# An encoder layer with gathered experts: pieces of other tiles three gather slots apart, and the second tile's attention ahead of the first gather

## The chip, the cores and the metric

One core of one Trainium2 chip runs the whole layer in one program. The metric is the time of the program on the device in microseconds (us), the median of several runs.

## What is computed

One layer of a bidirectional encoder on 512 tokens of width 1024, all in float32. Token mixing has two head groups that read the same normalised input: four heads of latent attention with a rotary part (MLA) and four heads of gated linear attention in chunks of 64 tokens, forward and backward (GLA). Channel mixing (PEER) takes, for each token and each of 8 heads, 16 of 16384 single-neuron experts by product keys. The core of it:

```python
o_mla = block_attention(q_mla, k_mla, v_mla)          # 4 heads, blocks of 128 queries
o_gla = rmsnorm(o_f + o_b, g_gla_norm) * silu(r)      # both scan directions
x = x + gt1 * rmsnorm(concat([o_mla, o_gla]) @ w_out, g_post_mix)
h = rmsnorm(x, g_pre_ffn) * (1.0 + sc2) + sh2
qry = (h @ w_peer_q).reshape(P, 8, 256)
v1, i1 = top_k(qry[..., :128] @ sub_keys_1.T, 16)     # and v2, i2 with sub_keys_2
top_s, pos = top_k(v1[..., :, None] + v2[..., None, :], 16)
eidx = cand_i[pos]                                    # 16 experts per token and head
a = einsum('phkd,pd->phk', expert_u[eidx], h)
w = softmax(top_s) * gelu(a)
y = einsum('phk,phkd->pd', w, expert_v[eidx])
x = x + gt2 * rmsnorm(y, g_post_ffn)
```

## The kernel before

The 512 tokens are four tiles of 128 (`NT`). The first part computes modulation, projections, GLA states and the attention of tile 0. The second part is a stream of 512 gathers: 32 units (a unit is one tile and one head, `n = tile * 8 + head`) of 16 slots each, and slot `m = 16 n + g`. A slot serves 64 tokens twice: 128 rows, each with `expert_u` and `expert_v` side by side (8 KB), are fetched by one indirect DMA of POOL (L548, 1 MB) into a ring buffer.

In a slot, four engines work in a chain. DVE: `dot` (L1629), the product of the rows with the tokens. ACT: `weigh`, Gelu (L763), times gate (L767), onto a diagonal (L774). PE: `expert` (L1215), the diagonal times the `expert_v` half of the buffer, summed in PSUM. POOL: the next gather into that buffer, after a wait for `rows_summed`. The ring has 7 buffers up to slot 100; further ones join at slots 100, 101, 144 and 224 (`JOINS`, `O_SLOTS`).

Each engine runs a list of its own in program order; semaphores join them. What is not the slot's own work is laid between the slots by hand, per slot number, in every engine's list:
- Attention of tiles 1 to 3, in bursts of two heads: `scores` (L992), `rope_scores` (L998), `turn_probs` (L1006), `values` (L1014) on PE; `row_max` (L1454), `normalise_probs` (L1459) on DVE; `softmax` (L676), `copy_probT` (L681), `copy_values` (L686) on ACT. `burst_step` gives the burst and the step of a slot; a burst takes 10 slots, and most steps follow their source by one slot. Heads 4 and 5 (tile 1) begin ahead of slot 0.
- Out-projection of tiles 1 to 3, `project_out` (L1123), one step of 16 per slot from `OUT_FROM`; then `square_y`, `norm_y`, `square_x`, `norm_x`, `transpose_h2` (L1131), `copy_h2T`.
- The PEER queries: `query_tile0` (L1149) for tile 0, one head per unit, and `query_rest` (L1163) for the others from slot 82; `unit_scores` (L1178).
- The choice of the 16 experts: `topk_stage` 0 to 12 on DVE (L1560 to L1602), `spread_idx` and `spread_gates` on PE (L1185), `take_idx` (L1606), `finish_gates`, `take_gates` on DVE, `exp_top` on ACT (L756).

Ahead of slot 0 stand, for tile 0: `gla_output` (its last matmuls L1101), `square_gla` (L717), `mix_heads` (L1514 to L1521), `transpose_mix` (L1108), `copy_mixT` (L710), `project_out(0)`, the norms (L726 to L734 on ACT, L1526 to L1540 on DVE), `transpose_h2(0)`, `copy_h2T(0)` (L740), `query_tile0(0)`, `copy_early` (L746), `unit_scores(0)`, the 13 stages of top-k, `spread_idx(0)`, `take_idx(0)`. SP issues the loads (query weights L406 and L418, `w_out` L409, x L421) and the copies that put h2 of a tile twice over (`copy_beside`, `copy_away`).

## Time and profile before

| | |
|---|---|
| median of 3 runs | 1683.51 us (1683.21 to 1684.45) |
| the profiled execution | 1681.68 us |
| its span | 1679.9 us |
| busy PE / DVE / ACT / POOL | 72% / 69% / 42% / 37% |
| DMA | 608.94 MB, mean 362 GB/s |
| chain that ended last | DMA 45%, PE 22%, DVE 18%, ACT 11%, issue 3%, POOL 1% |
| L1215 PE expert products | 702.8 us busy in 2048 records |
| L1629 DVE dots | 626.4 us busy, 1226 ns each |
| L548 gathers | 512, median 22.0 us from issue to landing |

The costliest rows of the page are those of the slot's own work. A busy share over the whole span says little here, since the parts before and within the stream have different limits; the slices and windows tell them apart. The profile's line numbers are those of the code above.

### The profile page before, as it was taken

What the parts mean: (1) busy time and instruction counts of PE and PEld (TensorE: products, weight loads), DVE (VectorE), ACT (ScalarE), POOL (GpSimd) and SP (SyncE); (2) the same over time, 40 slices, a digit from 0 to 9 for tenths busy, and PEclk for the clock granted to TensorE, in tenths of its full rate; (3) what the DMA queues carried; (4) which work ended last, traced back from release to release, by engine and by line L of the source; (5) the groups of instructions that cost most, each with busy time, mean ns of one, the idle gap of its engine ahead of it and who ended that gap; (6) DMA issues with size and microseconds to landing.
All of it is one profiled execution on the core that took longest, in us unless ns stands there. A gap on an engine that the chain in (4) does not pass through costs nothing.

```text
span 1679.9 us, 15743 instructions
## 1 busy us (share of the span) xinstructions
PE 1217.0 (72%) x4608; PEld 438.6 (26%) x4608; DVE 1155.5 (69%) x2633; ACT 704.3 (42%) x1973; POOL 615.4 (37%) x578
## 2 busy tenths in 40 slices
PE   6999986786988766677777766567667666566575
PEld 3665556332332211122222111111111111111110
DVE  6898536666666666676666677777777777777754
ACT  4435412445555433354444434444444444444443
POOL 1542301232333343444343444344544434334330
PEclk9999998798999899999999678876776777777766
DMA  9960123997899999999999999999999999999994
GB/s 348 356 240 26 51 101 110 379 361 290 321 355 396 390 390 405 416 426 427 426 426 426 427 427 427 426 427 427 426 427 427 426 426 426 427 426 427 427 427 179
DMA packets 90374, 608.94 MB, mean 362 GB/s; under 512 B 10384, under 2 KB 10640, under 8 KB 21296
## 3 DMA queue, kind: packets, MB, share of 16 engines
q0 software_dynamic: 74880, 545.29, 78.7%
q1 hardware_dynamic: 15408, 62.65, 10.2%
q8 instruction: 36, 0.59, 0.1%
q14 instruction: 50, 0.41, 0.1%
HBM read 600.04 MB, written 2.10 MB: 358 GB/s over the span
## 4 chain that ended last, share of the span: by engine, by line
DMA 45%; PE 22%; DVE 18%; ACT 11%; issue 3%; POOL 1%; ACTq 0%; DVEq 0%; SPq 0%; POOLq 0%
DMA arena<-in_uv,arena 44%; PE ps L1215 9%; DVE arena L1629 6%; DVE arena L1314 3%; PE ps L1123 2%; ACT L763 2%; ACT arena L774 2%; PE ps L880 2%; ACT arena L767 2%; ACT L756 2%; PE ps L1149 1%; PE ps L1178 1%; ACT arena L763 1%; PE ps L992 1%; PE ps L1014 1%
## 5 line engine op out<-in xcount | busy, mean ns | idle before, releaser
L1215 PE MATMUL ps<-arena 128*64 128x512 f32 x2048 | 702.8, 774 | 408.2 <-ACT arena L774 407.3
L548 POOL DMA_INDIRECT arena<-in_uv,arena x512 | 546.4, 1067 | 902.2 <-PE ps L1215 785.2
L1629 DVE CUSTOM_DVE_ANT_0 arena<-arena 128x1024 f32<-128x1024 f32 x512 | 626.4, 1226 | 248.5 <-DMA arena<-in_uv,arena 240.5
L763 ACT ACTIVATE arena<-arena 128x1 f32<-128x1 f32 x512 | 103.5, 202 | 681.2 <-DVE arena L1629 680.7
L1215 PEld LDWEIGHTS ps<-arena 128*64 128x64 f32 x2048 | 119.0, 159 | 854.2 <-ACT arena L774 818.6
L774 ACT ACTIVATE arena<-arena 128x64 f32<-128x64 f32 x512 | 178.0, 348 | 48.9 <-ACT arena L767 2.2
L767 ACT ACTIVATE arena<-arena 128x1 f32<-128x1 f32 x512 | 150.7, 294 | 18.6
L1163 PE MATMUL ps<-arena 128*128 128x384 f32 x256 | 120.8, 555 | 0.0
L1123 PE MATMUL ps<-arena 128*128 128x512 f32 x128 | 69.3, 643 | 2.0 <-ACT arena L710 2.0
L1560 DVE MAX8 arena<-ps 128x8 f32<-128x128 f32 x32 | 9.6, 299 | 88.7 <-PE ps L1178 88.7
L1314 DVE CUSTOM_DVE_ANT_0 arena<-arena 128x1024 f32<-128x1024 f32 x48 | 69.0, 1492 | 2.0 <-DMA arena<-in_ada 1.7
L1163 PEld LDWEIGHTS ps<-arena 128*128 128x128 f32 x256 | 39.6, 195 | 93.7 <-issue 93.5
L501 POOL TENSOR_TENSOR wlo<-arena,whi 128x1024 fp32r<-128x1024 f32 x14 | 39.2, 2797 | 57.3 <-ACT whi L596 57.1
L763 ACT ACT_TABLE_LOAD x45 | 57.7, 1283 | 4.2 <-DVE arena L1629 3.3
L1149 PE MATMUL ps<-arena 128*128 128x128 f32 x256 | 47.5, 331 | 4.2 <-issue 3.0
L1149 PEld LDWEIGHTS ps<-arena 128*128 128x128 f32 x256 | 38.5, 226 | 42.9 <-issue 41.4
L1185 PEld LDWEIGHTS ps<-arena 128*64 128x64 f32 x512 | 29.3, 162 | 52.9 <-issue 45.2
L1629 DVE DVE_READ_ACCUMULATOR2_ANT arena<- 128x1 f32 x512 | 42.1, 82 | 0.0
L756 ACT ACT_TABLE_LOAD x31 | 39.8, 1283 | 0.5
L1178 PEld LDWEIGHTS ps<-arena 128*128 128x128 f32 x128 | 24.9, 274 | 39.0 <-issue 38.3
L1178 PE MATMUL ps<-arena 128*128 128x128 f32 x128 | 33.2, 403 | 0.5 <-ACT arena L746 0.5
L1606 DVE CAST arena<-ps 128x16 uint32<-128x16 f32 x32 | 5.6, 173 | 38.4 <-PE ps L1185 38.4
(225 smaller groups left out, 1233.3 us busy)
## 6 DMA issues: line engine op xcount, KB each, us to landing
arena<-in_ada SPq DMA_DIRECT2D x16, 1024.0 KB, 5.8
arena<-in_wpq SPq DMA_DIRECT2D x32, 512.0 KB, 7.5
arena<-in_win SPq DMA_DIRECT2D x18, 512.0 KB, 7.5
arena<-in_ada POOLq DMA_DIRECT2D x8, 1024.0 KB, 9.2
arena<-in_uv,arena POOLq DMA_INDIRECT x512, 22.0
arena<-in_wout SPq DMA_DIRECT2D x1, 4096.0 KB, 13.5
arena<-in_x SPq DMA_DIRECT2D x7, 512.0 KB, 8.9
arena<-arena SPq DMA_DIRECT2D x14, 256.0 KB, 13.6
```

Source lines behind the costliest of these rows:

```text
L548: g.indirect_dma_start(ring[slot], None, uv_d, bass.IndirectOffsetOnAxis(ap=eidx[:, n % 4, c, j:j + 1], axis=0),).then_inc(rows_in[slot], 16)
L756: tell(a.activation(etop[:, n % 4], tops[:, n % 4], ACT.Exp, bias=nmx[:, n % 4:n % 4 + 1], accum_out=tsum[:, n % 4:n % 4 + 1]), topk_exp)
L763: tell(a.activation(agelu[:, n % 4, j, c:c + 1], adot[:, n % 4, j, c:c + 1], ACT.Gelu), gelu_done)
L767: tell(a.activation(wexp[:, n % 4, j, c:c + 1], agelu[:, n % 4, j, c:c + 1], ACT.Copy, scale=gates[:, n % 4, j, c:c + 1]), weight_done)
L774: tell(a.activation(dg[:, m % 4], fold, ACT.Copy, scale=wexp[:, n % 4, j, c:c + 1]), diag_ready)
L1123: last = mm(ps[:, out_banks(t) + half], mixT[:, k, t * P:(t + 1) * P], wout[:, k, half * 512:(half + 1) * 512], start=(k == 0), stop=(k == ...
L1149: last = mm(ps[:, 6, (2 + half) * P:(3 + half) * P], w[:, k], h2T[:, k, 0:P], start=(k == 0), stop=(k == KD - 1), skip_group_check=True)
L1163: last = mm(ps[:, 4 + half, 0:SEQ - P], wq_half[half][:, k], h2T[:, k, P:], start=(k == 0), stop=(k == KD - 1), skip_group_check=True)
L1178: last = mm(ps[:, 6, half * P:(half + 1) * P], q, keys[:, half], start=True, stop=True)
L1215: last = mm(ps[half * HALF:(half + 1) * HALF, 2 * (t % 2) + c], dg[:, m % 4], rows[:, D + half * 512:D + (half + 1) * 512], start=(n % PH ...
L1314: tell(v.tensor_tensor_reduce(out=ada[:, n % 4, j], in0=ada[:, n % 4, j], in1=cact, scale=1.0, scalar=0.0, op0=ALU.mult, op1=ALU.add, accu ...
L1629: v.tensor_tensor_reduce(out=rows, in0=rows, in1=twice[t][:, c], scale=1.0, scalar=0.0, op0=ALU.mult, op1=ALU.add, accum_out=adot[:, n % 4 ...
```

## The change

What it does, in the order of the engines' lists:

- **Slots of the pieces.** A burst of two heads takes 14 slots (`BURST_FROM`); its pieces on the next engine come about three slots after their source: scores 0, rope 1, row_max and softmax 4, normalise and turn 7, copies 9 and 10, values 11, copies 13. Four bursts lie in the stream (slots 0 to 55), not five and a part of one. `take_idx`, `take_gates` and the stages of top-k come at slots 3, 9 and 7 to 15 of a unit (before: 0, 8 and 5 to 15); `finish` goes from 13 to 15, `square_sums` from 8 to 4.
- **Out-projection** of tile 1 lies at two of three slots from slot 2, of tiles 2 and 3 at 39 to 54 and 57 to 72. `query_rest` starts at slot 87.
- **Attention of tile 1** (heads 4 to 7) is complete before slot 0, in four PSUM banks.
- **Way to the first gather.** `project_out(0)` does the attention half of the features before the mix, the GLA half after it. `gla_output(1)` comes after y of tile 0, `gla_output(2)` and `(3)` after `unit_scores(0)`, and `mix_heads(2)`, `(3)` after `take_idx(0)`. h2T of tile 0 is copied half by ACT, half by DVE. Six stages of the second top-k come before slot 0, seven in slots 0 to 3; `query_tile0(2)` moves from before slot 0 to slots 0 to 3.
- **Memory and loads.** `state` moves out of the top-k's area, into x tiles and `O_DIAG`, `gsq` becomes one buffer (so `square_gla` waits for the tile before), `onehot` and `gmix` move. Three buffers of query weights replace four first ones and two later ones (`wq_home`); three weights are loaded early, the next two after `copy_beside(0)`. The ring's first buffer waits for `og_done`, the fifth for `mix_ready`.

The core of the diff (uses of renamed buffers and banks are left out):

```diff
-BURSTS = 6
-OUT_FROM = {1: 12, 2: 38, 3: 54}
-QUERIES_FROM = 82
+BURST_FROM = {2: 0, 3: 14, 4: 28, 5: 42}
+OUT_AT = {1: [2 + 3 * i // 2 for i in range(16)], 2: [39 + i for i in range(16)], 3: [57 + i for i in range(16)]}
+QUERY_AT = [[87 + i // 2 if h == 0 else 80 + 16 * h + i for i in range(16)] for h in range(PH)]
...
             sp.wait_ge(kd_done, 4)
-            for h in range(2):
-                for half in range(2):
-                    sp.dma_start(wq_first[h][half], wpq_d[h, half]).then_inc(first_in[h], 16)
+            sp.wait_ge(qdec_ready, 8)
+            for i in range(3):
+                load_query(i)
             sp.wait_ge(ds_done, 4)
             sp.wait_ge(o_done, 4)
             sp.dma_start(wout, wout_d).then_inc(wout_in, 16)
...
+                if t == 0:
+                    sp.wait_ge(o_done, 8)
...
-            load_query(4)
-            load_query(5)
             copy_beside(0)
-            sp.wait_ge(query_done, 1)
+            for i in range(3, 5):
+                load_query(i)
+            sp.wait_ge(og_done, NT)
             reload_x(1)
-            for i in range(6, 14):
+            for i in range(5, 14):
...
+                        pool.wait_ge(og_done, NT)
+                    elif slot == 4:
                         pool.wait_ge(mix_ready, NT)
-                    elif slot == 6:
-                        pool.wait_ge(query_done, 4)
...
-                half, k = i // KD, i % KD
+                half, k = (i // 4 % 2, i % 4 + 4 * (i // 8)) if t == 0 else (i // KD, i % KD)
...
+            for n in range(4, 8):
+                softmax(n)
             square_gla(0)
             root_gla(0)
+            copy_mixT(0)
+            for n in range(4, 8):
+                copy_probT(n)
+            square_y(0)
+            for n in range(4, 8):
+                copy_values(n)
+            square_x(0)
             square_gla(1)
             root_gla(1)
-            copy_mixT(0)
+            copy_h2T(0)
+            copy_early(0)
             copy_mixT(1)
-            square_y(0)
             square_gla(2)
             root_gla(2)
-            square_x(0)
             square_gla(3)
             root_gla(3)
             copy_mixT(2)
             copy_mixT(3)
-            copy_h2T(0)
-            softmax(4)
-            softmax(5)
-            copy_early(0)
             copy_early(1)
             exp_top(0)
-            copy_probT(4)
-            copy_probT(5)
-            copy_early(2)
-            copy_values(4)
-            copy_values(5)
             for n in range(UNITS):
...
-                    if g == 1 and 0 < n <= TILE0_QUERIES:
+                    if n == 0 and g == 5 or g == 2 and 0 < n <= TILE0_QUERIES:
                         copy_early(n + 2)
-                    if g == 3 and n + 1 < UNITS:
+                    if g == (2 if n else 4) and n + 1 < UNITS:
                         exp_top(n + 1)
-                    if g == 8 and n and n % PH == 0:
+                    if g == 4 and n and n % PH == 0:
                         square_sums(n // PH - 1)
-                    if g == 11 and n and n % PH == 0:
+                    if g == 13 and n and n % PH == 0:
...
+                if step == 0:
+                    scores(n)
+                elif step == 1:
+                    rope_scores(n)
+                elif step == 7:
+                    turn_probs(n)
+                    turn_probs(n + 1)
+                elif step == 11:
+                    values(n)
+                    values(n + 1)
                 for t in range(1, NT):
-                    if 0 <= m - OUT_FROM[t] < 2 * KD:
-                        project_out(t, m - OUT_FROM[t])
-                    elif m == OUT_FROM[t] + 23:
+                    if m in OUT_AT[t]:
+                        project_out(t, OUT_AT[t].index(m))
+                    elif m == OUT_AT[t][-1] + 11:
                         transpose_h2(t)
+                for h in range(PH):
+                    for i in range(2 * KD):
+                        if m == QUERY_AT[h][i]:
+                            query_rest(h, i)
 
             pe.wait_ge(zeros2, 24)
             pe.wait_ge(att_ready, 8)
             gla_output(0)
-            gla_output(1)
-            transpose_mix(0)
             for i in range(KD):
                 project_out(0, i)
-            transpose_mix(1)
+            transpose_mix(0)
+            for n in range(4, 8):
+                turn_probs(n)
             for i in range(KD, 2 * KD):
                 project_out(0, i)
-            gla_output(2)
-            gla_output(3)
-            transpose_mix(2)
-            transpose_mix(3)
+            for n in range(4, 8):
+                values(n)
+            gla_output(1)
             transpose_h2(0)
             for i in range(2 * KD):
                 query_tile0(0, i)
             unit_scores(0)
+            transpose_mix(1)
+            gla_output(2)
+            gla_output(3)
+            spread_idx(0)
+            transpose_mix(2)
             for i in range(2 * KD):
                 query_tile0(1, i)
-            spread_idx(0)
+            transpose_mix(3)
             unit_scores(1)
             spread_gates(0)
-            turn_probs(4)
-            turn_probs(5)
-            for i in range(2 * KD):
-                query_tile0(2, i)
-            values(4)
-            values(5)
             for n in range(UNITS):
-                if n + 1 < UNITS:
-                    spread_idx(n + 1)
                 for g in range(GATHERS):
                     m = n * GATHERS + g
+                    if g == (0 if n else 4) and n + 1 < UNITS:
+                        spread_idx(n + 1)
                     expert(n, g)
-                    if g == 4 and n + 2 < UNITS:
+                    if g == (4 if n else 6) and n + 2 < UNITS:
                         unit_scores(n + 2)
-                    if g == 6 and n + 1 < UNITS:
+                    if g == (6 if n else 8) and n + 1 < UNITS:
                         spread_gates(n + 1)
-                    if g == 10 and n and n % PH == 0:
+                    if g == 11 and n and n % PH == 0:
                         sum_squares(n // PH - 1)
-                    if g >= 8 and n < TILE0_QUERIES:
-                        query_tile0(n + 3, 2 * (g - 8))
-                        query_tile0(n + 3, 2 * (g - 8) + 1)
+                    if n == 0 and g < 4:
+                        for i in range(4):
+                            query_tile0(2, 4 * g + i)
+                    if n == 0 and g >= 12:
+                        for i in range(4):
+                            query_tile0(3, 4 * (g - 12) + i)
+                    if 0 < n < TILE0_QUERIES and g >= 9:
+                        for i in range(16 * (g - 9) // 7, 16 * (g - 8) // 7):
+                            query_tile0(n + 3, i)
                     token_mixing(m)
-                    i = m - QUERIES_FROM
-                    if 0 <= i < 16 * PH:
-                        query_rest(i // 16, i % 16)
...
+                if step == 4:
+                    row_max(n)
+                    row_max(n + 1)
+                elif step == 7:
+                    normalise_probs(n)
+                    normalise_probs(n + 1)
                 for t in range(1, NT):
-                    if m == OUT_FROM[t] + 18:
+                    after = m - OUT_AT[t][-1]
+                    if after == 6:
                         norm_y(t)
-                    elif m == OUT_FROM[t] + 21:
+                    elif after == 10:
                         norm_x(t)
 
+            for n in range(4, 8):
+                row_max(n)
             mix_heads(0)
+            for n in range(4, 8):
+                normalise_probs(n)
+            dve.wait_ge(bc_evac, 8)
+            norm_y(0)
+            norm_x(0)
             mix_heads(1)
-            dve.wait_ge(bc_evac, 8)
-            row_max(4)
-            row_max(5)
+            dve.wait_ge(h2T_done, 1)
+            tell(v.tensor_copy(h2T[:, 4:8, 0:P], ps[:, out_banks(0) + 1].rearrange("p (d q) -> p d q", d=4)), h2T_evac)
+            for k in range(STAGES):
+                topk_stage(0, k)
+            take_idx(0)
+            mix_heads(2)
+            mix_heads(3)
             link(v.tensor_tensor(fold, ident[:, 0:HALF], ident[:, HALF:P], ALU.add))
             link(v.tensor_copy(both[:, 1], fold), fold_ready)
-            norm_y(0)
-            mix_heads(2)
-            norm_x(0)
-            mix_heads(3)
-            for k in range(STAGES):
-                topk_stage(0, k)
-            normalise_probs(4)
-            take_idx(0)
-            normalise_probs(5)
+            for k in range(3):
+                topk_stage(1, k)
             finish_gates(0)
+            for k in range(3, 6):
+                topk_stage(1, k)
             take_gates(0)
-            for k in range(STAGES):
-                topk_stage(1, k)
             for n in range(UNITS):
                 for g in range(GATHERS):
                     dot(n, g)
                     if n + 1 < UNITS:
-                        if g == 0:
+                        if g == (3 if n else 7):
                             take_idx(n + 1)
-                        if g == 4:
+                        if g == (5 if n else 7):
                             finish_gates(n + 1)
-                        if g == 8:
+                        if g == (9 if n else 11):
                             take_gates(n + 1)
-                    if n + 2 < UNITS and g >= 5:
-                        for k in (g - 5,) if g < 13 else {13: (8, 9), 14: (10,), 15: (11, 12)}[g]:
+                    if n == 0 and g < 4:
+                        for k in {0: (6, 7), 1: (8, 9), 2: (10,), 3: (11, 12)}[g]:
+                            topk_stage(1, k)
+                    if n == 0 and g >= 9:
+                        for k in {9: (0,), 10: (1,), 11: (2, 3), 12: (4, 5), 13: (6, 7), 14: (8, 9, 10), 15: (11, 12)}[g]:
+                            topk_stage(2, k)
+                    if 0 < n < UNITS - 2 and g >= 7:
+                        for k in (g - 7,) if g < 13 else {13: (6, 7), 14: (8, 9), 15: (10, 11, 12)}[g]:
                             topk_stage(n + 2, k)
-                    if n and n % PH == 0 and g == 13:
+                    if n and n % PH == 0 and g == 15:
                         finish(n // PH - 1)
                     token_mixing(n * GATHERS + g)
```

## Rows read from the trace of the kernel before

**Rows 1.** The page's 40 equal slices of the span: DMA share in tenths, GB/s.

```profile
DMA  9960123997899999999999999999999999999994
GB/s 348 356 240 26 51 101 110 379 361 290 321 355 396 390 390 405 416 426 427 426 426 426 427 427 427 426 427 427 426 427 427 426 426 426 427 426 427 427 427 179
```

**Rows 2.** Windows: stretch, length, busy (x) of PE, PEld, DVE, ACT, POOL, clock, share, GB/s.

```profile
310.00:470.00 160.00, 131.05 (x559) 55.10 (x560) 104.03 (x258) 83.14 (x221) 47.61 (x47) 0.89 0.88 331
470.00:700.00 230.00, 169.20 (x614) 53.62 (x614) 148.96 (x359) 98.92 (x281) 87.84 (x80) 0.93 1.01 390
910.00:1610.00 700.00, 450.39 (x1490) 105.02 (x1490) 509.23 (x1240) 297.32 (x930) 303.45 (x283) 0.74 1.01 427
```

**Rows 3.** Waits from 301 to 700 us: us in total, times, longest.

```profile
POOL arena L548 <- PE ps L1215: 261.7, 120, 7.2
PE ps L1215 <- ACT arena L774: 91.1, 65, 4.7
DVE arena L1606 <- PE ps L1185: 23.6, 7, 7.6
DVE arena L1454 <- PE ps L998: 16.5, 4, 6.8
```

**Rows 4.** Timeline of DVE (L1454) and PE (L1215) in slots 0 to 4.

```profile
299.15 1.97 PE L1215 MATMUL ps<-arena 128*64 128x512 f32 x4 [1.86 <-ACT arena L774]
307.24 0.69 DVE L1454 TENSOR_REDUCE arena<-ps 128x1 f32<-128x512 f32 x1 [6.84 <-PE ps L998]
311.30 1.08 PE L1215 MATMUL ps<-arena 128*64 128x512 f32 x4 [3.08 <-ACT arena L774]
316.62 1.98 PE L1215 MATMUL ps<-arena 128*64 128x512 f32 x4 [4.25 <-ACT arena L774]
```

**Rows 5.** Timeline ahead of the first gather: start, us, engine, line, what it waited for.

```profile
219.43 0.46 PE L1089 MATMUL ps<-arena 128*128 128x128 f32 x2 [3.01 <-DVE arena L1485]
229.35 0.69 DVE L1521 TENSOR_TENSOR arena<-arena 128x512 f32<-128x512 f32 x1
242.53 7.03 PE L1123 MATMUL ps<-arena 128*128 128x512 f32 x16
...
259.56 1.23 DVE L1540 TENSOR_TENSOR arena<-arena 128x1024 f32<-128x1024 f32 x1
...
264.12 1.57 PE L1131 MATMUL ps<-arena 128*128 128x128 f32 x8
266.86 5.94 PE L1149 MATMUL ps<-arena 128*128 128x128 f32 x32 [1.17 <-ACT arena L740]
276.42 3.81 PE L1149 MATMUL ps<-arena 128*128 128x128 f32 x32 [2.43 <-issue]
```

**Rows 6.** Timeline of DVE: top-k of unit 0, first and last, and the first dot.

```profile
274.09 0.30 DVE L1560 MAX8 arena<-ps 128x8 f32<-128x128 f32 x1 [10.52 <-PE ps L1178]
...
283.99 0.17 DVE L1600 SCALAR_TENSOR_TENSOR arena<-arena 128x16 f32<-128x16 f32 x1
...
296.81 1.21 DVE L1629 CUSTOM_DVE_ANT_0 arena<-arena 128x1024 f32<-128x1024 f32 x1
```

**Rows 7.** Timeline of POOL: the first gather and the eighth.

```profile
285.75 1.01 POOL L548 DMA_INDIRECT arena<-in_uv,arena  x1 [91.36 <-DVE arena L1606]
...
301.40 0.94 POOL L548 DMA_INDIRECT arena<-in_uv,arena  x1 [7.15 <-PE ps L1215]
```

**Rows 8.** Timeline of SP: the query weights that follow the first six.

```profile
292.35 171.69 SPq L418 DMA_DIRECT2D arena<-in_wpq  x8
```

**Rows 9.** Timeline of PE at the high clock, 325 to 340 us.

```profile
325.71 1.16 PE L1014 MATMUL ps<-arena 128*128 128x128 f32 x8
326.80 1.08 PE L1215 MATMUL ps<-arena 128*64 128x512 f32 x4
...
332.55 1.88 PE L992 MATMUL ps<-arena 128*128 128x512 f32 x4
...
336.01 1.13 PE L998 MATMUL ps<-arena 64*128 64x512 f32 x4
```

More of the change, by code:

```diff
@@ L105 @@
 JOINS = (0,) * 7 + (100, 100, PH * TOPK + TOPK, 14 * TOPK)
-O_STATE = O_TAB
-O_GMIX = O_STATE + 4 * 896
+O_STATE = [O_X + D + 896 * i for i in range(3)] + [O_DIAG]
+O_PAD = O_BC + 3 * D + 512
 O_TOPK = O_TAB
@@ L230, in build @@
         ring = [at(o, 2 * D) for o in O_SLOTS]
-        wq_half = [at(O_WQ + half * D, KD, P) for half in range(2)]
-        wq_first = [[at(O_X + 3 * D, KD, P), at(O_DECAYED + D, KD, P)], [at(O_X + D, KD, P), at(O_X + 2 * D, KD, P)]]
+        wq = [at(o, KD, P) for o in (O_WQ, O_WQ + D, O_DECAYED + D)]
         q_early = at(O_QT, 3, 2, P)
@@ L307, in build @@
         h2_ready, h2T_done, h2T_evac = sem("h2_ready"), sem("h2T_done"), sem("h2T_evac")
-        wq_in = [sem(f"wq_in{half}") for half in range(2)]
-        first_in = [sem(f"first_in{h}") for h in range(2)]
+        wq_in = [sem(f"wq_in{b}") for b in range(3)]
         query_done, early_evac, half_evac = sem("query_done"), sem("early_evac"), sem("half_evac")
@@ L738, in copy_h2T @@
                 act.wait_ge(h2T_done, t + 1)
-                for j in range(2):
+                for j in range(2 if t else 1):
                     tell(a.activation(h2T[:, 4 * j:4 * j + 4, t * P:(t + 1) * P],
@@ L1079, in _ @@
             chunk_scores(1)
-            scores(4)
-            rope_scores(4)
+            for n in (4, 6):
+                scores(n)
+                rope_scores(n)
             def gla_output(t):
@@ L1162, in query_rest @@
                         pe.wait_ge(half_evac, 2 * (h - 1) + half + 1)
-                last = mm(ps[:, 4 + half, 0:SEQ - P], wq_half[half][:, k], h2T[:, k, P:],
+                last = mm(ps[:, 4 + half, 0:SEQ - P], wq[b][:, k], h2T[:, k, P:],
                           start=(k == 0), stop=(k == KD - 1), skip_group_check=True)
```

157 lines of the change are left out of this document (76 added, 81 removed).

## The prediction, made before the changed kernel was run

> **What bounds the kernel now.** I read the slices of the page first, then stages by windows, then the waits, then single rows. The slices show three lives of the kernel: a part without gathers (about 285 us), a part in which the DMA engines are nearly but not quite full, and a long part at 426 to 427 GB/s [rows 1]. The windows put numbers to them [rows 2]. From 910 to 1610 us POOL issues 283 gathers in 700 us, 2.47 us each, at a DMA share of 1.01: that part is bounded by the bytes of the gathers, and nothing that the change does on PE, DVE or ACT can be seen there unless it gets slower than 2.46 us a slot. From 310 to 470 us it is different: 47 gathers in 160 us, 3.4 us each, 331 GB/s. From 470 us on the share is again 1.01; the lower 390 GB/s there goes with the copies of h2 and x (14 of 256 KB, 16 of 128 KB on the page), which both kernels make.
>
> So time can be won in two places only: the start of the first gather, and the stretch from 310 to 470 us. What the second place costs today: (427 - 331) / 427 x 160 us = 36 us of DMA time by bytes, or (1.01 - 0.88) x 160 = 21 us by the share; I work with 36 and keep 21 as the low end.
>
> Who makes the stretch slow is in its waits [rows 3]. POOL waits for PE's expert product (the ring has only seven buffers before slot 100), PE waits for ACT's diagonal, and DVE waits for PE's position scores. The last is the lever. At slot 2 DVE stands 6.84 us in front of `row_max`, because `rope_scores` was queued on PE only at slot 1, behind an expert product that itself had to wait for DVE and ACT; behind that wait stand the dots of the next slots, and then PE has nothing to do for 3.08 and then 4.25 us [rows 4]. Each engine's piece was placed one slot after its source, and PE runs two to three slots behind DVE, so DVE has to stop.
>
> **The start, step by step.** Times are those of the profiled execution.
> - Up to the first `gla_output` nothing changes but `scores(6)` with its rope part, which PE does while DVE masks: 1.9 + 1.1 us after 216.4, done by 219.5, hidden by the mask that PE waits for anyway until 219.43 [rows 5]. The four `row_max` and four softmax (0.85 us each) lie beside `gla_output(0)`. The first token tile's GLA output is complete at 226.1 in both.
> - Before, PE does `gla_output(1)`, waits for the mix, then does 16 out-projection steps of tile 0 (two records each), ending at 242.53 + 7.03 = 249.6 [rows 5]. After, half the steps (the attention half of the features) start at once at 226.1, warm by then: 6.9 us, to 233. The mix is ready at 230.0 [rows 5], so its transpose costs 0.6 us, four `turn_probs` 2.2 us, then the other half 7 us: y of tile 0 at about 242.6, 7 us earlier.
> - `norm_y`, `norm_x` and their squares: before, 249.6 to 260.8 with the mixes of tiles 2 and 3 between them [rows 5]. After, they follow each other alone: square and root 1.5, two passes of 1.3 and 1.2, square 1.5, two passes: 8.7 us, to 251.3. Values of heads 4 to 7 (3.7 us) and `gla_output(1)` (4.9 us) lie under it on PE, 242.5 to 251.1: no cost, but with no cover left.
> - Transpose of h2 about 1 us on a warm PE (1.57 before), the copies now on two engines; but `mix_heads(1)` stands ahead of DVE's copy (to 254.6, then 0.7): h2T at 255.4, against 266.8. Queries of head 0: between 3.81 and 5.94 us by the two rows of L1149 [rows 5]; I take 5, since PE idles 3 us before. With copy and scores DVE starts top-k at 262.3, against 274.09. The top-k takes 10.1 us (274.09 to 284.16) [rows 6]: found at 272.4.
> - PE's `transpose_mix(1)`, `gla_output(2)`, `gla_output(3)` lie under the top-k, 0.6 + 4.9 + 4.9 us from 262.1, and end at 272.5. This is a near tie with `found`. Spread, cast, issue take 1.6 us as before: **first gather at 274.1 against 285.75 [rows 7], 11.7 us earlier** (11 to 13 by the bounds of the queries; 5 us of PE late there would cost 5, as PE has no cover left). The mixes of tiles 2 and 3, which the fifth buffer needs, end at 278.6; the fifth issue falls at 279.1. No stall.
> - The first dot needs more now: queries of head 1, their scores, three stages of the second top-k, `finish_gates`, three stages, `take_gates`. I add it up to 288.7, against 296.81 [rows 6], 8 us earlier. The eighth gather follows the first expert product, 4.6 us after the first dot before (296.81 to 301.40), so at 293.3. Seven gathers (17.2 us), the reload of x 1 and one query weight keep the DMA engines busy from 275 until about 294.5: no hole.
> - SP's queue: before, six query weights and x 1 are issued ahead of the first gather, the next weights at 292.35 [rows 8]; after, five, and x 1 moves to `og_done` 4 at 272.5, so half a megabyte of weights and half of x join the stream: 1.2 us each, **2.4 us back**. The waits added are all met early: SP's for `qdec_ready` ahead of the first weights (and of `w_out`, issued at 211.6, behind them) is long past by then, its `o_done` 8 ahead of the copies falls at 246, before h2 at 251; only DVE's for `h2T_done` has top-k behind it, and top-k could not start sooner. The third copy beside tile 0 still waits for the first two (7 us), well before the first dot.
>
> **The stretch after it.** A slot costs DMA 2.46 us for its gather plus two weights of 1.2 us in 16 slots, 2.61 in all. On PE, at full clock, start to start [rows 9]: expert 1.01, scores 1.8, rope 1.1, values 1.1 and 0.9, a step of the out-projection 0.9, a head's queries 3.9, the small matmuls 1.5 in 16 slots. Counted over slots 0 to 63, before: 64 x 1.01 + 5 bursts x 5.7 + 42 out steps x 0.86 + 4 query heads x 3.85 + 6 for the small ones + 2 for transposes = 153 us, 2.38 a slot. (The window says 131.05 / 47 = 2.79 at a clock of 0.89, which is 2.48: near enough.) After: 4 bursts, 39 steps, 5 heads: 148 us, 2.31 a slot. So **PE is the second bound, only just below DMA**: at the clock of 0.89 it needs 2.60 us a slot if it never idles. Before, PE was busy 82% of the stretch; the order with three slots between pieces takes away the stops of DVE in front of `row_max` and `take_idx` (16.5 and 23.6 us of waiting [rows 3]), which is what starves ACT and then PE. I take 88% busy, halfway between the old share and 94%: 2.31 / (0.89 x 0.88) = 2.95 us a slot, 0.34 lost on each of some 58 slots (as many as had gone out by 470 us), 20 us lost where 36 are lost now. **Gain 16 us**. At the old 82%: 3.16, 32 us lost, gain 4. If all waits vanish, PE's 2.60 hides behind DMA's 2.61 and the whole 36 come back. ACT's table loads (1.28 us each, two for every softmax) stay, less one pair.
>
> In slots 0 to 3 the work is thickest: four query steps each and topk(1)'s last stages on DVE. Unit 0 (slots 0 to 15) needs of PE 16.2 + 5.8 + 1.1 + 1.8 + 10 steps 8.6 + two heads 7.7 + 1.5 = 43 us, of DVE 16 dots 19.7 + top-k 5.4 and 10.1 + attention and casts 3.7 = 39, of DMA 39.3 + three weights 3.7 = 43. Most of the 20 us will be lost there.
>
> From slot 100 the ring has 8 to 11 buffers. DVE's slots 13 to 15 of a unit now hold 7 stages (2.0, 0.9 and 2.6 us beside dots of 1.23), 9.2 us where DMA gives 7.4; 1.8 us late once in 16 slots is inside the ring's slack (11 x 2.46 us less about 10 for landing, dot, diagonal, product and issue). Cost nothing; without that cover 1.8 x 28 units = 50 us. The later `take_idx` (slot 3) is still ahead of the gather that needs it (slot 5 with 11 buffers). The tail is the same.
>
> **Sum.** 1679.9 - 11.7 + 2.4 - 16 = 1654.6 of span. The medians of the runs are 3.6 us above the span (1683.5 against 1679.9; the profiled execution itself took 1681.7): **1658.2 us**.
>
> **Rivals.**
> - *The loss stays.* PE, not the waits, sets the stretch: its 2.31 us a slot at a clock of 0.75 (the window from 910 us on has 0.74) is 3.08, 27 us lost, and any idle time adds to it. With the gain of the start alone, 11.7 - 2.4 = 9.3 us, the end is 1674; with 27 us lost, 1665; I put it at 1671. For it: unit 0 fills three engines at once. Against: PE's waits for ACT in the rows. 22%.
> - *The loss nearly vanishes.* 5 us lost: 1683.5 - 9.3 - 31 = 1643. For it: from 470 us on the stream is full although PE still had out-projection. 13%.
> - *The start does not move*, because the heads 4 to 7 fill just the holes that PE's path had: the forecast without the 11.7, 1670. Against: every step of the sum above. It falls in the range of the first rival, 5%.
> - *Slower: PE falls to the low clock in slots 0 to 63.* A thinner spread work leaves PE short idle pieces everywhere; an expert product takes 1.97 us at the low clock, 1.2 GHz, and 1.08 at the high one, 2.4 GHz [rows 4]. At a mean clock of 0.6 the 2.31 us become 3.85, (3.85 - 2.61) x 58 = 72 us lost: 1683.5 - 9.3 + 36 = 1710. It decides where the loss passes 36 + 9.3 us, which is 3.39 us a slot: from a mean of 0.68 down. Rows of before: 0.89 over the stretch [rows 2]. 5%.
> - *No change*: start and stretch cancel, clock near 0.7. 3%.
>
> On that clock, the Trainium skill (TensorE: Matmul & The Clock Gate, HAM oscillation) says that a PE which waits for data between groups of matmuls falls back to half rate and starts the next group cold. The trace agrees in kind: after PE's waits of 3.08 and 4.25 us stands a product of 1.98 us. By that rule the clock would rise once the long waits go: at 1.0 and 88% busy 2.63 us a slot, 1 us lost, 1639; it is the vanishing loss above with another cause, and lies just outside my range.
>
> **How the numbers follow.** Forecast 52%, at 1658, its own range 1650 to 1665. Range for 8 in 10: 1643 to 1675, which leaves out the slower rival, no change, and the edges of the others. A change under 0.2% (3.4 us) could not be told from none: faster 0.92, same 0.03, slower 0.05.
>
> **What would show it.** First gather at 274 (later: the tie with `gla_output(3)` or the queries); first dot at 289; `row_max` of DVE without a wait of PE's rope scores; more than 52 gathers in the 160 us after 300 us, and a share of 0.95 or more; clock at 0.85 or more there; the long part unchanged at 2.46 us a gather. Wrong if the stretch keeps 331 GB/s, or if the long part's share falls below 1.

## The result, and the profile after

| | before | changed |
|---|---|---|
| median | 1683.36 us (1683.02 to 1684.45, 4 runs) | 1640.8 us (1640.05 to 1643.38, 4 runs) |
| profiled execution, span | 1681.68, 1679.9 us | 1641.28, 1639.5 us |
| ratio | | 0.9749 [0.9732, 0.9766] |

The change makes the kernel 43 us faster (38 us beside the kernel before on another chip, e0 below). I had forecast 1658, a gain of 25 us, with a range down to 1643: the sign and both places were right, the size was not.

First the page's slices of the changed kernel (DMA share, GB/s), which answer to [rows 1]:

```profile
DMA  8961124999999999999999999999999999999994
GB/s 346 359 221 67 39 104 149 384 426 412 422 359 407 383 392 410 426 427 426 427 426 427 427 427 427 427 426 428 427 426 427 427 426 426 427 426 427 427 426 165
```

Then its windows, which answer to [rows 2] (same columns):

```profile
310.00:470.00 160.00, 141.73 (x632) 57.69 (x632) 122.39 (x302) 88.20 (x240) 66.22 (x60) 0.95 1.01 409
470.00:700.00 230.00, 172.09 (x613) 53.62 (x611) 147.24 (x356) 97.56 (x287) 92.26 (x82) 0.92 1.02 401
910.00:1610.00 700.00, 461.42 (x1464) 105.74 (x1464) 496.79 (x1203) 294.55 (x926) 301.07 (x279) 0.71 1.01 427
```

From 310 to 470 us POOL issues 60 gathers where it issued 47, and the share is 1.01 where it was 0.88: the middle of the three lives is gone, and the DMA engines are full almost from the stream's start. The row says 409 GB/s and not 427 because copies from SBUF to SBUF now lie in it: SP issues four of them (h2 of tile 1, `copy_away`) at 439.43 us, where the kernel before issued them at 468.64, and around them the share is full while the bytes are fewer:

```profile
440.00:460.00 20.00, 16.47 (x71) 6.53 (x68) 12.77 (x33) 10.81 (x24) 8.62 (x8) 0.94 1.02 354
```

For the same reason 470 to 700 us has 401 GB/s where it had 390, at a full share in both. The long part is as it was, 427 GB/s, although its clock is a little lower (0.71 against 0.74). The waits from 301 to 700 us, against [rows 3]:

```profile
DVE arena L1648 <- DMA arena<-in_uv,arena: 110.4, 90, 4.1
PE ps L1232 <- ACT arena L788: 75.5, 59, 4.0
DVE arena L1579 <- PE ps L1194: 2.5, 2, 2.0
DVE arena L1473 <- PE ps L1012: 0.9, 2, 0.5
DVE arena L1625 <- PE ps L1201: 0.9, 1, 0.9
```

Two more rows of the kernel before, of the same window:

```profile
DVE arena L1629 <- DMA arena<-in_uv,arena: 61.5, 52, 3.7
DVE arena L1560 <- PE ps L1178: 15.8, 7, 3.7
```

DVE's stops in front of PE's results are gone: 16.5 us before `row_max` (now L1473) are 0.9, 23.6 before `take_idx` (L1625) are 0.9, 15.8 before the first stage of top-k (L1579) are 2.5. In their place DVE waits for gathers, 110.4 us where it was 61.5. The start, in the timelines of PE, POOL and DVE, against [rows 5 to 7]:

```profile
221.88 0.48 PE L1104 MATMUL ps<-arena 128*128 128x128 f32 x2
274.87 1.02 POOL L562 DMA_INDIRECT arena<-in_uv,arena  x1 [77.93 <-DVE arena L1625]
...
290.04 1.23 DVE L1648 CUSTOM_DVE_ANT_0 arena<-arena 128x1024 f32<-128x1024 f32 x1
...
294.65 0.94 POOL L562 DMA_INDIRECT arena<-in_uv,arena  x1 [10.65 <-PE ps L1232]
```

First gather 274.87 (I had 274.1), first dot 290.04 (288.7), eighth gather 294.65 (293.3). The part ahead of the changed code is not equally long in every execution: `gla_output(0)` (L1104, the first row) begins between 218.7 and 221.9 us in the profiles of the kernels below, at 219.43 in the kernel before. So intervals are compared from that row: first gather 66.3 us after it before, 53.0 after; eighth gather 82.0 and 72.8.

### The profile page after: what moved, and what is told of

Read it like the earlier page. It is cut to its first block, busy times and chain, and to the rows that moved or that the text cites. A ratio compares the mean times of both kernels' runs of the same rounds, so it can differ in the third digit from the quotient of the medians.

```text
span 1639.5 us, 15687 instructions
## 1 busy us (share of the span) xinstructions
PE 1218.0 (74%) x4608; PEld 437.5 (27%) x4608; DVE 1148.2 (70%) x2634; ACT 697.4 (43%) x1968; POOL 635.0 (39%) x578
## 3 DMA queue, kind: packets, MB, share of 16 engines
q1 hardware_dynamic: 15408, 62.65, 10.3%
## 4 chain that ended last, share of the span: by engine, by line
DMA 55%; PE 19%; DVE 18%; ACT 4%; issue 3%; POOL 1%; SPq 0%; ACTq 0%; DVEq 0%; POOLq 0%
DMA arena<-in_uv,arena 53%; PE ps L1232 8%; DVE arena L1648 6%; DVE arena L1333 3%; PE ps L1140 2%; PE ps L894 2%; PE ps L1164 1%; ACT arena L788 1%; POOL arena L562 1%; ACT arena L781 1%; DMA arena<-in_wout 1%; PE ps L1028 1%; PE ps L1179 1%; DMA arena<-in_x 1%; ACT arena L777 1%
## 5 line engine op out<-in xcount | busy, mean ns | idle before, releaser
L1232 PE MATMUL ps<-arena 128*64 128x512 f32 x2048 | 716.3, 798 | 372.2 <-ACT arena L788 370.3
L562 POOL DMA_INDIRECT arena<-in_uv,arena x512 | 567.1, 1108 | 839.5 <-PE ps L1232 732.1
L1232 PEld LDWEIGHTS ps<-arena 128*64 128x64 f32 x2048 | 126.1, 163 | 826.2 <-ACT arena L788 766.2
L1140 PE MATMUL ps<-arena 128*128 128x512 f32 x128 | 67.5, 628 | 0.7 <-DMA arena<-in_wout 0.7
L1179 PEld LDWEIGHTS ps<-arena 128*128 128x128 f32 x256 | 41.3, 200 | 96.4 <-issue 94.4
L515 POOL TENSOR_TENSOR wlo<-arena,whi 128x1024 fp32r<-128x1024 f32 x14 | 37.7, 2692 | 53.3 <-ACT whi L610 53.1
L1164 PE MATMUL ps<-arena 128*128 128x128 f32 x256 | 43.9, 318 | 3.0 <-DVE arena L1689 3.0
L1164 PEld LDWEIGHTS ps<-arena 128*128 128x128 f32 x256 | 36.5, 217 | 35.0 <-issue 31.8
L1201 PEld LDWEIGHTS ps<-arena 128*64 128x64 f32 x512 | 27.5, 154 | 51.0 <-DVE arena L1619 23.6
L1194 PEld LDWEIGHTS ps<-arena 128*128 128x128 f32 x128 | 20.8, 232 | 37.2 <-issue 36.6
L894 PE MATMUL ps<-arena 128*128 128x512 f32 x64 | 29.4, 614 | 0.0
L1194 PE MATMUL ps<-arena 128*128 128x128 f32 x128 | 27.8, 350 | 1.6 <-ACT arena L760 1.6
L1201 PE MATMUL ps<-arena 128*64 128x8 f32 x512 | 26.2, 209 | 3.2 <-DVE arena L1633 2.9
```

The costliest lines, as they stand in the source:

```text
L562: g.indirect_dma_start(ring[slot], None, uv_d, bass.IndirectOffsetOnAxis(ap=eidx[:, n % 4, c, j:j + 1], axis=0),).then_inc(rows_in[slot], 16)
L894: last = mm(ps[:, i], w[:, k % 2, i * P:(i + 1) * P], h1T[:, k], start=(k == 0), stop=(k == KD - 1), skip_group_check=True)
L1140: last = mm(ps[:, out_banks(t) + half], mixT[:, k, t * P:(t + 1) * P], wout[:, k, half * 512:(half + 1) * 512], start=(k == 0), stop=(k == ...
L1164: last = mm(ps[:, 6, (2 + half) * P:(3 + half) * P], wq[b][:, k], h2T[:, k, 0:P], start=(k == 0), stop=(k == KD - 1), skip_group_check=True)
L1179: last = mm(ps[:, 4 + half, 0:SEQ - P], wq[b][:, k], h2T[:, k, P:], start=(k == 0), stop=(k == KD - 1), skip_group_check=True)
L1201: last = mm(ps[kk * HALF:(kk + 1) * HALF, 7, c0 + c * PAIRS:c0 + (c + 1) * PAIRS], ident[:, c * HALF:(c + 1) * HALF], table[:, kk * PAIRS: ...
```

## The experiments, and what each showed

Each is an edit of the changed kernel, e7 one of the kernel before. The chips differ a little (the kernel before takes 1683.4 us beside the changed one, 1678.7 to 1681.3 beside the others), so ratios to the kernel before on the same chip are what to compare. e1 to e4 share one chip, e0, e5, e6 and e8 another, e7, e9 and e10 a third, e11 has its own; differences in us between chips are good to a few us only.

| | what | median us | before us | ratio [interval] |
|---|---|---|---|---|
| | changed | 1640.8 | 1683.4 | 0.9749 [0.9732, 0.9766] |
| e0 | changed, another chip | 1641.2 | 1679.5 | 0.9776 [0.9745, 0.9807] |
| e1 | bursts close again | 1656.5 | 1678.7 | 0.9862 [0.9842, 0.9881] |
| e2 | choice close again | 1649.6 | 1678.7 | 0.9816 [0.9795, 0.9837] |
| e3 | both close again | 1663.6 | 1678.7 | 0.9903 [0.9882, 0.9924] |
| e10 | two slots | 1643.6 | 1678.8 | 0.9786 [0.9768, 0.9804] |
| e7 | before, with three slots | 1663.4 | 1678.8 | 0.9911 [0.9894, 0.9928] |
| e5 | more PE work | 1667.3 | 1679.5 | 0.9927 [0.9901, 0.9953] |
| e6 | less PE work | 1641.6 | 1679.5 | 0.9771 [0.9745, 0.9797] |
| e11 | start later | 1650.8 | 1681.3 | 0.9821 [0.9804, 0.9839] |
| e4 | first gather later | 1640.4 | 1678.7 | 0.9768 [0.9748, 0.9787] |
| e9 | `gla_output(1)` early | 1643.4 | 1678.8 | 0.9792 [0.9774, 0.9809] |
| e8 | gates first | 1635.3 | 1679.5 | 0.9738 [0.9711, 0.9765] |

**Is it the distance?** e1 puts the pieces of the bursts back behind their sources, e2 those of the choice of experts, e3 both. DVE's lines stand for the others, whose steps the expectations name.

```diff
-                if step == 4:
+                if step == 2:
                     row_max(n)
                     row_max(n + 1)
-                elif step == 7:
+                elif step == 4:
                     normalise_probs(n)
...
-                        if g == (3 if n else 7):
+                        if g == (0 if n else 7):
                             take_idx(n + 1)
```

> The changed kernel with one part undone: within the stream's bursts of attention each piece is again one or two slots behind its source (rope 1, row_max 2, softmax 3, normalise 4, turns 5 and 6, values 7 and 8), four bursts from the same slots as in the changed kernel, everything else as changed. Theory D (distance): DVE stops in front of row_max again, about 4 us for each of four bursts as in the kernel before (16.5 us in 4 waits), and the stream loses most of it: 1651 to 1657 us. Theory L (load): the stretch got better because one burst and a half left the stream and the out-projection lies thinner; then the distance is worth nothing and the time stays at 1641, within 3 us. Theory C (clock): the gain is PE's higher clock; the time then follows the granted clock of 310 to 470 us, below 0.92 if slower.

> The changed kernel with the other part undone: from unit 1 on take_idx, finish_gates and take_gates stand at slots 0, 4 and 8 again and the top-k stages at 5 to 15 (bursts stay three slots apart). Theory D: the waits in front of take_idx and the first top-k stage come back (23.6 and 15.8 us over 7 units before, of which the units up to slot 64 count): 8 to 12 us slower, 1649 to 1653. Theory L: 1641 within 3 us.

> Both parts undone together: all pieces one slot after their source as before, on the changed start and the changed load of the stream. Theory D: the whole gain of the stretch goes, and only the earlier start (10.9 us) and a little of the load stay: 1662 to 1672, with 310 to 470 us at 350 GB/s or less. Theory L: 1641 to 1646. If it lies between, the two share the gain, and this run says how.

Theory D (distance) holds in all three. e1 costs 15 us against the changed kernel (e0), e2 8, e3 22 by the medians; against e4, which is as fast as the changed kernel and ran on the same chip, 16, 9 and 23. The window of e3 from 310 to 470 us, and its waits from 290 to 690 us:

```profile
310.00:470.00 160.00, 131.45 (x577) 52.72 (x576) 109.36 (x276) 83.47 (x229) 57.34 (x52) 0.93 0.92 353
```

```profile
DVE arena L1650 <- DMA arena<-in_uv,arena: 53.8, 42, 3.6
DVE arena L1627 <- PE ps L1201: 23.4, 7, 6.7
DVE arena L1581 <- PE ps L1194: 22.0, 7, 5.2
DVE arena L1475 <- PE ps L1012: 13.6, 3, 4.9
```

The three waits are back near their old size, and 52 gathers leave in place of 60. The clock is 0.93 with them, against 0.95 without. By my sum that is 2.31 / 0.93 - 2.31 / 0.95 = 0.05 us a slot, an estimate of 3 of the 22 us: the clock is not what the waits take away (theory C falls).

e10 tries the value between:

```diff
-                if step == 4:
+                if step == 3:
                     row_max(n)
...
-                        if g == (3 if n else 7):
+                        if g == (2 if n else 7):
                             take_idx(n + 1)
```

> The changed kernel with pieces two slots after their source where it has three: row_max and softmax at step 3, normalise 5, turns 6, copies 8 and 9, values 9, copy of values 11; take_idx, take_gates and top-k at slots 2, 8 and 6 to 15. The undone version with one slot costs 22 us. If the waits of DVE vanish once the distance covers PE's lag of about two slots: within 3 us of the changed kernel. If each slot of distance counts alike: 8 to 12 us slower.

2 us slower than e0 by the medians, and the intervals of the two ratios overlap: two slots already cover nearly all of PE's lag. Waits of 6.8 and 10.4 us before L1473 and L1579 come back in its trace, with hardly a cost, since the ring covers them.

e7 does that part alone, on the old start and the old load:

```diff
-                    if step == 2:
+                    if step == 4:
                         row_max(n)
                         row_max(n + 1)
-                    elif step == 4:
+                    elif step == 6:
                         normalise_probs(n)
...
-                        if g == 0:
+                        if g == 3:
                             take_idx(n + 1)
```

> One part alone: the kernel before, with its old start, its old load of the stream and its bursts of ten slots, but with DVE's and ACT's pieces further from their sources: row_max and softmax at step 4, normalise 6, turns 7, copies of the transposed probabilities 8, values 9, and take_idx, finish_gates, take_gates, top-k at slots 3, 5, 9, 7 to 15. Theory D (distance): undoing it on the changed kernel cost 22 us of the 42 that the change brings, so alone it brings about 22: 0.987 of the kernel before, 1661 on a chip where that takes 1683; somewhat less, 10 to 20 us, if the tight end of the ten-slot burst (copy, values and copy of values in consecutive slots) or PE's larger load (five bursts) holds it back. Theory L: no gain alone, within 4 us of the kernel before.

15 us alone, where undoing it costs 22. Its window:

```profile
310.00:470.00 160.00, 136.81 (x611) 56.63 (x610) 113.42 (x281) 91.52 (x240) 64.20 (x54) 0.95 0.95 373
```

The share is 0.95 with DVE's stops mostly gone (6.3 us before `row_max`). What is still lost may be due to the fuller load, five bursts in 50 slots in place of four in 56, or to the tight end of the ten-slot burst, where ACT waits 19.0 us for PE's `values` (5.9 in the kernel before). No run takes the two apart.

**Which engine binds the stretch now?** e5 computes one of a slot's two expert products twice in slots 0 to 63, e6 leaves out the k steps 1, 3 and 5 of the out-projection of tiles 1 to 3.

```diff
-                for half in range(2):
+                for half in ((0, 0, 1) if m < 64 else (0, 1)):
                     last = mm(ps[half * HALF:(half + 1) * HALF, 2 * (t % 2) + c], dg[:, m % 4],
...
+                if t and k in (1, 3, 5):
+                    return
                 last = mm(ps[:, out_banks(t) + half], mixT[:, k, t * P:(t + 1) * P],
```

> The changed kernel with the first of the two expert products of each slot computed twice in slots 0 to 63 (half of the tokens of tile 0 get those terms twice): 0.5 us more PE work per slot, 32 us in all. If PE binds the early stream, as my sum had it (2.31 us of work a slot at full clock, close to DMA's 2.61), most of the 32 us comes out at the end: 20 us slower or more, since (2.36 + 0.5) us a slot passes 2.61 by 0.25 to 0.3 even if PE never waits, 16 us, and waits add. If PE has room, because it waits for the diagonals in 75 us of idle time that the added work fills: 0 to 8 us slower.

> The changed kernel without three of eight k steps in the out-projection of tiles 1 to 3 (their outputs are off): 18 steps of 0.86 us, 15 us of PE work taken out of slots 2 to 72. If PE's load still costs time in the stretch (share below 1.01 in some windows), 3 to 6 us faster than the changed kernel. If the DMA engines are full there and nothing else is left to win: same within 2 us.

More costs 26 us, less brings nothing. The added product is dearer than the 0.5 us of my expectation. At the high clock the expert product of a slot takes 1.08 us with two products in the code, in the kernel before [rows 9] as in the changed one, and 1.93 us in e5, so 0.85 us more:

```profile
331.89 1.93 PE L1232 MATMUL ps<-arena 128*64 128x512 f32 x6
```

Windows from 310 to 470 us of e5 and of e6:

```profile
310.00:470.00 160.00, 159.75 (x658) 63.83 (x656) 104.62 (x259) 75.15 (x209) 58.38 (x51) 1.00 0.92 351
```

```profile
310.00:470.00 160.00, 132.01 (x594) 55.11 (x592) 119.22 (x296) 87.94 (x239) 68.02 (x59) 0.91 1.00 403
```

With more work PE is busy 159.75 of 160 us at full clock, 160 / 51 = 3.14 us a gather, and the sum of the prediction says the same, 2.31 + 0.85 = 3.16. That is 0.5 us above DMA's 2.61, for 51 gathers 27 us. So 88% was no ceiling of PE; it is what PE shows when DMA sets the pace. With less work its busy time falls by 10 us and DMA stays full. The changed kernel stands on DMA's side of the edge, by an estimated 0.2 us a slot: 2.31 / 0.95 = 2.43 against 2.61.

**What does the start count, and from which event?** e11 puts unused matmuls ahead of the first query, e4 delays only the first gather, e9 undoes one piece of the shorter way.

```diff
                         pe.wait_ge(o_evac, 5)
+                        for _ in range(12):
+                            mm(ps[:, 6], ident, const[:, 0:512], start=True, stop=True, skip_group_check=True)
...
-            take_idx(0)
             mix_heads(2)
             mix_heads(3)
+            take_idx(0)
...
             gla_output(0)
+            gla_output(1)
             for i in range(KD):
                 project_out(0, i)
...
-            gla_output(1)
             transpose_h2(0)
```

> The changed kernel with 12 unused matmuls of 128x512 ahead of the first query of head 0, and nothing else: by the rows at the high clock 10.3 us more before the first gather, which then comes at about 285, as in the kernel before, with first dot and eighth gather as much later. If the start counts one for one, as my sum took it: 10 us slower than the changed kernel, 0.9835 of the kernel before, with 310 to 470 us as full as in the changed kernel. If the early stream takes up part of a later start: 5 us or less. This prices the shorter way by itself: what is then left between this kernel and the one before (about 27 us) is the stream's order and load alone.

> The changed kernel, but DVE does the mixes of tiles 2 and 3 ahead of take_idx(0), as an order that delays the first gather alone: 5.6 us later, at 280.4, with the first dot where it was (290). If the start of the first gather counts one for one, as my sum took it: 1646.5. If the first dot and the release of the first buffer set the pace (the windows of the changed kernel show a share of 0.91 from 300 to 320 us, a hole of 2 to 4 us), part of the delay falls into that hole: 1643 to 1645. If only the first dot counts: 1641.

> The changed kernel with one piece of the shorter way undone: gla_output(1) stands ahead of the out-projection of tile 0 again, as before, not under the norms: PE reaches y of tile 0 4.9 us later and everything after it moves by about that, first gather at 279 to 280, first dot at 295. If the start counts one for one: 4 to 5 us slower than the changed kernel (0.9775 plus 0.003: 0.9802 of the kernel before). If the start counts for less than its delay: 0 to 2 us.

e11: 9.6 us slower than e0 by the medians, on another chip; by the ratios 8 us against e0 and 12 against the changed kernel. All of the start is 10.3 us later (eighth gather at 304.30, L1104 at 221.24: 83.1 us, against 72.8), the stretch from 320 to 480 us has the same 409 GB/s, and from L1104 to the end of the span it takes 1428.8 us, against 1417.6 in the changed kernel and 1418.7 in e0. That is one for one, within what these spreads allow. e4 tells which event counts. PE's L1104 and POOL's first and eighth gather in e4:

```profile
219.28 0.49 PE L1104 MATMUL ps<-arena 128*128 128x128 f32 x2
277.44 1.01 POOL L562 DMA_INDIRECT arena<-in_uv,arena  x1 [81.77 <-DVE arena L1625]
...
291.58 0.94 POOL L562 DMA_INDIRECT arena<-in_uv,arena  x1 [5.65 <-PE ps L1232]
```

Its first gather comes 5.2 us later from L1104 (58.2 against 53.0), its eighth does not (72.3 against 72.8), and it is not slower beyond the intervals: 0.9768 lies between the two ratios of the changed kernel. The window from 300 to 320 us of e4 shows why the delay is free:

```profile
300.00:320.00 20.00, 20.00 (x105) 8.68 (x104) 16.38 (x45) 11.40 (x35) 11.02 (x10) 1.00 1.01 424
```

The changed kernel has a hole there (341 GB/s, share 0.91): its first seven gathers are nearly through before the eighth may leave. In e4 they start later and fill the hole, and the DMA engines idle ahead of them instead. So in the changed kernel the start is counted from the release of the first buffer, not from the first gather. My expectation for e4 had this as one of three answers; my sum had the other.

e9 came out 2 us slower than e0, with overlapping intervals, where I had 4 to 5 or 0 to 2: it does not decide. Its first and eighth gathers come 3.6 us later from L1104, not 4.9. The out-projection of the changed kernel had to wait 0.72 us for `w_out` after `gla_output(0)`, and in e9 `w_out` is there in time. That its PE now waits 5.16 us for DVE's norms, where the changed one waits 0.24, costs nothing: the norms are the path there in both.

**A better version.** If the release counts, the gates must come sooner.

```diff
+            finish_gates(0)
+            take_gates(0)
-            for k in range(3):
-                topk_stage(1, k)
-            finish_gates(0)
-            for k in range(3, 6):
-                topk_stage(1, k)
-            take_gates(0)
...
-                    if n == 0 and g < 4:
-                        for k in {0: (6, 7), 1: (8, 9), 2: (10,), 3: (11, 12)}[g]:
+                    if n == 0 and g < 5:
+                        for k in {0: (0, 1, 2), 1: (3, 4, 5), 2: (6, 7, 8), 3: (9, 10), 4: (11, 12)}[g]:
...
+            exp_top(0)
             copy_mixT(2)
             copy_mixT(3)
             copy_early(1)
-            exp_top(0)
...
+            spread_gates(0)
             unit_scores(1)
-            spread_gates(0)
...
-                    if g == (0 if n else 4) and n + 1 < UNITS:
+                    if g == (0 if n else 5) and n + 1 < UNITS:
                         spread_idx(n + 1)
```

> A version meant to beat both. The changed kernel, with the gates of unit 0 made ahead of the second top-k: exp_top(0) right after root_gla(3), finish_gates and take_gates(0) before any stage of it, spread_gates(0) ahead of unit_scores(1), and the thirteen stages of the second top-k laid over slots 0 to 4. The first dot comes at about 284 in place of 290, so the eighth gather at about 289 in place of 294.65. If the hole between 300 and 320 us (share 0.91, 341 GB/s, 2 to 4 us) comes from the late release of the first buffers: 2 to 4 us faster than the changed kernel. If it comes from the thick slots 0 to 3 on PE (3 us a slot against 2.46): no change, since the dots of these slots are then only spaced differently, or up to 2 us slower for the fuller DVE.

1635.3 us beside 1641.2 for e0 on the same chip: 6 us faster by the medians, the fastest kernel here. The intervals of the two ratios overlap, but the slowest of its four runs (1637.5) is faster than the fastest of e0's (1640.1). PE's L1104, POOL's first and eighth gather, and DVE's first dot in e8:

```profile
219.07 0.49 PE L1104 MATMUL ps<-arena 128*128 128x128 f32 x2
272.12 1.01 POOL L562 DMA_INDIRECT arena<-in_uv,arena  x1 [76.66 <-DVE arena L1625]
...
280.78 1.23 DVE L1648 CUSTOM_DVE_ANT_0 arena<-arena 128x1024 f32<-128x1024 f32 x1
...
285.24 1.20 POOL L562 DMA_INDIRECT arena<-in_uv,arena  x1 [3.99 <-PE ps L1232]
```

The first gather is where it was (53.1 us after L1104), the eighth 66.2 after it in place of 72.8: 6.6 us. The end moves by 6 us by the medians, and by 4.5 us if the two profiled executions are counted from L1104 (1414.2 us to the end of the span, 1418.7 in e0), more than the 2 to 4 that I expected. The window from 300 to 320 us goes from 347 GB/s in e0 to 409 (the two rows below are e0's and e8's). Here the hole is closed without a later first gather:

```profile
300.00:320.00 20.00, 20.00 (x98) 7.85 (x99) 15.28 (x41) 12.08 (x35) 9.43 (x9) 1.00 0.93 347
```

```profile
300.00:320.00 20.00, 17.97 (x73) 7.06 (x74) 16.54 (x48) 9.82 (x33) 7.88 (x8) 0.83 1.00 409
```

## Why the prediction was right or wrong

- **The bounds** (start and 310 to 470 us as the only two places): right. The 401 GB/s after 470 us, 390 before, are copies that moved, as the share is full in both. The long part stayed at 427 GB/s with DVE's fuller last slots and the later `take_idx`; the cover that I named for them, the ring, holds.
- **The start, walked through piece by piece**: right within 1.4 us at first gather, first dot and eighth gather, and in the tie with `gla_output(3)` (`take_idx` waited 0.45 us for the spread behind it). Two misses cancel in this. Counted from the first `gla_output` row I had the first gather at 274.1 - 219.43 = 54.7 us and it came at 53.0: I had taken over the 6.7 us of `gla_output(0)` from a trace where its first matmuls ran slowly (0.80 us a pair, 0.49 here), and it took 5.2. The row itself began 2.5 us later.
- **What the start is worth**: my sum had 11.7 us, the runs show 9, and luck kept the difference small. From L1104 the first gather came even 66.3 - 53.0 = 13.3 us earlier, but "no hole" was wrong: the window from 300 to 320 us shows one, (427 - 341) / 427 x 20 = 4.0 us, where the kernel before was full (411 and 429 GB/s from 290 to 300 and 300 to 310 us). What is left, 9.3 us, agrees with the eighth gather, 82.0 - 72.8 = 9.2 us earlier. The 2.4 us of moved loads were not tested.
- **The mechanism in the stretch** (DVE stopping in front of pieces one slot behind their source): right, shown by e1, e2, e3 and e7. The rival that PE's load or the clock alone sets the loss falls: e3 has the changed load and nearly the same clock, and is 22 us slower. The load has a smaller part (below).
- **Its size**: the step that failed. I wrote "I take 88% busy, halfway between the old share and 94%" at the old clock of 0.89, hence 2.95 us a slot, 20 us lost, gain 16. Measured: 60 gathers in 160 us, 2.67 us each, at a full DMA share of 1.01. The 409 GB/s still look like a loss of (427 - 409) / 427 x 160 = 7 us by bytes, but these are the copies that moved into the window, no idle time. So practically the whole 36 us came back, not 16: with the 9.3 of the start, less the 2.4 of moved loads, that makes 43, where 43 were measured (38 for e0). The share of 88% came true (141.73 of 160) and yet the time was another, because busy share is a result here and no cause: once the stops are gone, PE idles for DMA. e5 shows that PE can be busy all the time. The right question was whether PE's need without idling, 2.60 by my own sum, lies below DMA's 2.61; the answer was the "vanishing" rival, to which I gave 13%. The clock of 0.89, carried over too, was also no constant: it was 0.95, so the need was 2.31 / 0.95 = 2.43 us. The 21 us by the share, my low end of what the stretch cost, was too low.
- **The rule of the Trainium skill** (TensorE: Matmul & The Clock Gate, HAM oscillation) on waiting and clock went with a result of 1639, which is near what came. I read its row too favourably: after PE's wait of 3.08 us stands a product of 1.08 us, at the high clock, and only after that of 4.25 us one of 1.98 [rows 4]. The clock did rise, but in e3 it is 0.93 with all the stops present, and e3 is 22 us slower. So the rule's number was near and its mechanism a small part.
- **How the gain divides**, by undoing, where it is 38 us (e0): distance 22 (1663.6 - 1641.2), start and load together 15 to 16. Of these the start is about 9 (less the 2.4 of moved loads, if they cost that), so the load about 6 to 9. The bytes agree roughly: with the stops present the changed load makes 353 GB/s from 310 to 470 us (e3) and the old one 331, (353 - 331) / 427 x 160 = 8 us. In e7 distance alone gives 15, so the parts are not simply additive. Load alone was not run; its part stands here as a difference only.

## What to carry to other kernels

Engines that run lists in program order should take another engine's result no sooner than that engine's lag behind them; here two slots were nearly enough, and one cost 22 us. When two resources are near each other, compare their needs without idling, and do not carry an old busy share over to the new kernel: if the waits that go are the cause of the idleness, the next bound appears whole. With a ring of buffers, look at the start for where the DMA engines idle: ahead of the first transfer, or in a hole before the first release. Only the one that binds is worth bringing forward; here, after the change, it was the release.

## What was not expected of the hardware

PE's granted clock from 310 to 470 us rose from 0.89 to between 0.93 and 0.96 in nearly all versions, with the stops (e3, 0.93) or without (e11, 0.96), on the new load or on the old one (e7, 0.95). In e6, which has less work, it was 0.91, and in e5, where PE hardly waits, 1.00.

The part ahead of the changed code moves by up to 3 us from one execution to the next (`gla_output(0)` from 218.74 to 221.88 us), so single events of two profiles are to be compared from a common row. Even from that row they are not exact: e2, e3 and e6 have the changed kernel's code up to slot 0, and their first gather comes 54.5 to 54.6 us after it, where the changed kernel, e0 and e1 have 53.0. Differences of 2 us between single profiles say nothing.
